# A two-layer hybrid decoder step on eight cores: another order of the attention stage's steps

## The chip, the cores and the metric

The kernel runs on all 8 cores of one Trainium2 chip, with no exchange between them. The metric is the device time of the slowest core, in microseconds (us). The names of the engines in the profile are PE (TensorE, matrix products; PEld its weight loads), DVE (VectorE), ACT (ScalarE), POOL (GpSimd) and SP (SyncE, which only issues transfers here).

## What is computed

Two layers over a residual stream of width 1024, for four prompts of 4096 rows and 128 decoding sequences of 8 rows. The reference, cut to one layer:

```python
def _layer(x, c, pos, attend, conv_prev, p):
    mod = jnp.dot(jax.nn.silu(c), p['w_ada']) + p['b_ada']
    sh_a, sc_a, g_a, sh_f, sc_f, g_f = [m[:, None, :] for m in jnp.split(mod, 6, axis=-1)]
    h = _rmsnorm(x, p['g_attn']) * (1 + sc_a) + sh_a
    q, k, v, zu, zv = jnp.split(h @ p['w_in'], IN_SPLITS, axis=-1)
    q = _rope(_rmsnorm(q.reshape(b, t, N_HEADS, HEAD_DIM), p['g_q']), pos)
    k = _rope(_rmsnorm(k.reshape(b, t, N_KV_HEADS, HEAD_DIM), p['g_k']), pos)
    a_out = attend(q, k, v, p['sinks'])          # window of 128, a sink per head
    u = jax.nn.gelu(zu)
    vg = _layernorm(jax.nn.gelu(zv).reshape(b, t, GMLP_GROUPS, GMLP_GW), p['ln_g'], p['ln_b'])
    s_out = _spatial_gate(u, vg, p['w_s'], p['b_s'])   # u * (causal 128x128 mixing of vg + b_s)
    x = x + g_a * (jnp.concatenate([a_out, s_out], axis=-1) @ p['w_out'])
    h = _rmsnorm(x, p['g_ffn']) * (1 + sc_f) + sh_f
    hu = h @ p['w_ffn_in']
    ext = jnp.concatenate([conv_prev.astype(hu.dtype), hu], axis=1)
    conv = p['conv_b'] + sum(p['conv_w'][j] * ext[:, j:j + t] for j in range(CONV_W))
    gate, up = jnp.split(conv, 2, axis=-1)
    x = x + g_f * ((jax.nn.silu(gate) * up) @ p['w_ffn_out'])
```

## The kernel before

**Split and stages.** Each core takes half of one prompt, 16 blocks of 128 rows with 3 blocks of halo ahead of them, and 16 of the decoding sequences as one more block of 128 rows: 20 columns of blocks. The residual stream stays in the chip's memory (XT, f32, features on partitions). Each layer has an attention stage, block by block, and then an FFN stage in three passes. The attention weights of a layer fit at once; modulation weights (w_ada) are streamed through two buffers during attention.

**Blocks and tiles.** The attention stage walks over blocks (Blk). Two neighbouring blocks make a tile (Tile) for what is done 256 rows wide: squares and norm sum (sq, nrm), scaling and modulation (xr on VectorE, h on ScalarE, four parts), the gelu projections (zv for each block, u in two halves for the tile), and the output projection w_out in four groups (wo) with four residual additions (xadd). The first block of each layer only gives keys and values. In what follows a block's number is its place among the others; the first block of a tile (`first`) has an odd number and the last (`last`) an even one.

**An order written out by hand.** `layer_flow` writes one list of steps (kind, block or tile, number), and all five engines walk through this one list, each doing its own part of a step and skipping those in which it has none. Each engine's queue is in order, so moving a step moves its instructions on every engine that has a part in it, waits included. The kinds that the text speaks of:

- sc: scores on PE (two key blocks, arg 0 and 1), exponential on ACT (L826). The second scores wait for the first exponential, since there is one pair of banks.
- mask: probabilities times a 0/1 mask on DVE (L1004). pv: probs x v on PE (L597). on: normalisation of the output on DVE (L1011 to L1016).
- to: transposes of the block's head output on PE (L620) and its copy to mixT on ACT (L861). z: spatial mixing on PE (L628, L630), gate (times u) to mixT on DVE (L1037). The two write different banks of the PV pair, and the next block's pv waits for both.
- wo: two 128-column groups of w_out over a tile (16 matmuls, L444). The first waits for ACT's copy and DVE's gate of the tile's last block. xadd: gated residual addition on DVE (L1049).
- qkv: projection of the block after next on PE, squares and v copy on ACT (L835, L841). ss: sum of squares on DVE (L1020), root on ACT (L845, L846). qn: head norm on DVE (L1025). rope: rotary work on POOL (L1240 to L1248). tqk: transposes of q and k on PE (L556), copy on ACT (L852).
- lnst: layer-norm statistics on DVE (L986, L992). lnr: their root on ACT (L819, L820). xh: the shift on DVE (L998), normalisation on POOL (L1263, L1265).
- ada: two blocks of modulation columns on PE, the issue of the next weights' load on POOL (L1182). mod: every fourth one's sum on DVE (L954).
- fq, fn, fs: squares, norm root and scaling for the first FFN pass, in the last two blocks of the stage.

nrm, zv, u, tqk, wo and bias share two PSUM banks in turn (`ring`); each waits until the one before the last has been read (`ring_free`). Gelu and Exp/Ln need different activation tables, loaded (ACT_TABLE_LOAD) when the function changes. In the order before, a pair of blocks has for PE: (even) sc.1, qkv, ada, pv, tqk, wo.3, to, z; (odd) sc.0, wo.0, sc.1, qkv, ada, pv, tqk, nrm, wo.1, to, z, zv, zv, u, u; (even) sc.0, wo.2, sc.1.

Of the kernel before, what the change touches and what calls it, by code (L numbers as in the profile page):

```python
# [86 lines left out]
def layer_flow(l):  # L87
# [32 lines left out]
    steps += stats(tiles[0]) + [("xh", B, 0) for B in tiles[0].full] + [("tqk", blks[0], 0)]  # L120
    for i, B in enumerate(blks):
        T, attn = B.T, not B.kv_only
# [9 lines left out]
        if tail == 2:  # L132
            steps += [("kv", None, 0)]
        if first and T.idx > 0:
            steps += [("xh", X, 0) for X in T.full[1:]]
        steps += [("fq", None, q)] if f is not None else []
        steps += [("sc", B, 0)] if attn else []
        steps += [("wo", before, p) for p in h1]
        steps += [("fn", None, q)] if f is not None else []
        steps += [("mask", B, 0), ("sc", B, 1)] if attn else []  # L140
        steps += [("xadd", before, p) for p in h1]
        if last:
            steps += xs[2]
        if i == 0:
            steps += [("wst", l, 0), ("bias", l, 0), ("bias", l, 1)]
        steps += [("qkv", proj, 0)] if proj else []
        if l == 0 or i > 1:
            steps += ada(2 if l == 0 and i < 11 else 1, B)
        if first and after2:
            steps += [("sq", after2, 0)]  # L150
        steps += [("mask", B, 1), ("pv", B, 0)] if attn else []
        if last:
            steps += xs[3]
            steps += [("lnst", after.full[0], 0)] if after else []
        steps += [("tqk", blks[i + 1], 0)] if i + 1 < len(blks) else []
        if first and after2:
            steps += [("nrm", after2, 0)]
        steps += [("on", B, 0)] if attn else []
        steps += [("ss", proj, 0)] if proj else []
        steps += [("wo", before, p) for p in h2]  # L160
        if last and after:
            steps += [("lnst", X, 0) for X in after.full[1:]] + [("lnr", after, 0)]
        steps += [("qn", proj, 0), ("rope", proj, 0)] if proj else []
        steps += [("to", B, 0)] if attn else []
        steps += [("fs", None, q)] if f is not None else []
        steps += [("xadd", before, p) for p in h2]
        if last and after:
            steps += [("xh", after.full[0], 0)]
        steps += [("z", B, 0)] if attn else []
        if first and after:  # L170
            g = gelus(after)
            steps += g[0:1] + xs[0] + g[1:2] + xs[1] + g[2:]
# [1342 lines left out]
```

## Time and profile before

| | |
|---|---|
| time, median of 3 runs | 1880.96 us (1878.59 to 2090.29) |
| the profiled execution | 1875.95 us, span 1874.4 us on its slowest core, core 6 |
| spans of the 8 cores | 1863.2 to 1874.4 us |
| attention stage, layer 0 and 1 | about 75 to 458 us, about 1025 to 1364 us |
| TensorE busy | 1605.5 us, 86% |
| VectorE, ScalarE, GpSimd busy | 1129.0, 995.3, 691.4 us |

All rows are of core 6 of the profiled execution. "L" and a number is a line of the kernel. A group names engine, line, operation, what it writes and reads with its shapes, and how many; in a timeline the first two numbers are its start and its length in us, and the bracket at the end is how long the engine had been idle before it and what released it. Ends of matmuls are modelled, so that neighbouring groups can overlap a little.

### The profile page before, as it was taken

The page shows a single profiled execution, that of the slowest core. Times are in us where ns is not written, and L with a number is a line of the kernel's source. Part 1 is how long each engine was busy: PE and PEld are TensorE (multiplying, and loading weights), DVE is VectorE, ACT ScalarE, POOL GpSimd, SP SyncE. Part 2 cuts the span into 40 slices and gives each one's busy share as a digit, 9 for nine tenths or more (in the row PEclk, how much of TensorE's full clock was granted, in tenths as well). Part 3 has the DMA queues.
Part 4 walks back from the last instruction along what each step waited for, and adds up shares of the span by engine and source line. Part 5 has one row for each costly group of instructions (what it writes and reads, how often), then busy time and mean ns, then how long its engine had stood idle before and what let it go on. Part 6 is the DMA issues. An engine that isn't in the chain of part 4 may idle for free.

```text
span 1874.4 us, 32580 instructions; the slowest of 8 cores (1863.2 to 1874.4 us)
## 1 busy us (share of the span) xinstructions
PE 1605.5 (86%) x11517; PEld 1015.2 (54%) x11572; DVE 1129.0 (60%) x2227; ACT 995.3 (53%) x1792; POOL 691.4 (37%) x951
## 2 busy tenths in 40 slices
PE   1477788776999999999996778778599999999998
PEld 1255555554555555555553455555466666656665
DVE  0244555654995499559922555456489649946972
ACT  2265556544665366447713656655466636644760
POOL 2244454460542154125412445345144315412530
PEclk9988899997999999999998889999799999999999
DMA  9982331151955295528395012102367649665835
GB/s 165 207 206 48 67 57 35 24 68 24 162 98 98 44 148 100 102 48 141 68 168 101 12 35 35 23 13 26 65 113 128 104 112 156 106 107 116 143 75 126
DMA packets 66381, 172.23 MB, mean 92 GB/s; under 512 B 12960, under 2 KB 31904, under 8 KB 65712
## 3 DMA queue, kind: packets, MB, share of 16 engines
q0 software_dynamic: 48224, 142.86, 46.2%
q1 hardware_dynamic: 18000, 27.29, 5.0%
q8 instruction: 98, 1.61, 0.3%
q14 instruction: 59, 0.48, 0.1%
HBM read 301.47 MB, written 11.49 MB: 167 GB/s over the span
## 4 chain that ended last, share of the span: by engine, by line
PE 75%; DVE 9%; ACT 6%; issue 4%; DMA 4%; another core or an unknown queue 1%; DVEq 0%; ACTq 0%; POOL 0%; SPq 0%; POOLq 0%
PE ps_ring L444 26%; PE ps_qkv L444 18%; PE ps_pv L685 16%; PE ps_scores L444 12%; DMA sb_XT<-xT 2%; ACT sb_OV L730 2%; DVE sb_OV L986 1%; ACT L826 1%; ACT sb_OV L790 1%; ACT sb_OV L826 1%; DMA sb_OV<-w_ffn_out 1%; DVE sb_XT L1049 1%; DVE sb_OV L1020 1%; DMA sb_OV<-w_ada 1%
## 5 line engine op out<-in xcount | busy, mean ns | idle before, releaser
L444 PE MATMUL ps_ring<-sb_OV 128*128 128x256 bf16 (+5 forms) x3604 | 549.0, 312 | 90.0 <-DVE sb_OV L1037 73.5
L444 PEld LDWEIGHTS ps_ring<-sb_OV 128*128 128x128 bf16 x3624 | 357.2, 103 | 257.7 <-issue 103.5
L1279 POOL TENSOR_TENSOR sb_OV<-sb_OV 128x368 bf16<-128x368 f32 (+2 forms) x264 | 260.6, 988 | 525.8 <-ACT sb_OV L897 525.0
L444 PE MATMUL ps_qkv<-sb_OV 128*128 128x370 bf16 (+4 forms) x1981 | 359.1, 336 | 20.5 <-issue 8.7
L685 PE MATMUL ps_pv<-sb_OV 128*128 128x368 bf16 (+2 forms) x2112 | 345.3, 325 | 12.8 <-DVE sb_XT L1125 7.6
L444 PEld LDWEIGHTS ps_qkv<-sb_OV 128*128 128x128 bf16 x2016 | 200.2, 101 | 167.0 <-issue 49.6
L685 PEld LDWEIGHTS ps_pv<-sb_OV 128*128 128x128 bf16 x2112 | 207.1, 98 | 148.3 <-issue 17.8
L444 PE MATMUL ps_scores<-sb_OV 128*128 128x370 bf16 (+2 forms) x1408 | 241.5, 324 | 0.0
L444 PEld LDWEIGHTS ps_scores<-sb_OV 128*128 128x128 bf16 x1408 | 137.4, 98 | 89.8
L892 ACT ACTIVATE sb_OV<-ps_scores,sb_small 128x368 f32<-128x368 f32 (+2 forms) x176 | 117.1, 666 | 107.9 <-PE ps_scores L444 107.9
L892 ACT ACTIVATE sb_OV<-ps_ring,sb_small 128x368 f32<-128x368 f32 (+2 forms) x176 | 117.0, 666 | 102.3 <-PE ps_ring L444 102.3
L1125 DVE SCALAR_TENSOR_TENSOR sb_XT<-ps_pv,sb_MOD,sb_XT 128x368 f32<-128x368 f32 (+2 forms) x80 | 48.6, 611 | 186.4 <-PE ps_pv L685 186.4
L892 ACT ACTIVATE sb_OV<-ps_qkv,sb_small 128x368 f32<-128x368 f32 (+2 forms) x176 | 117.0, 666 | 81.7 <-PE ps_qkv L444 81.7
L1004 DVE TENSOR_TENSOR sb_OV<-sb_OV,sb_msk 128x1024 bf16<-128x1024 bf16 x74 | 55.3, 747 | 150.2 <-ACT sb_OV L826 150.2
L1240 POOL TENSOR_TENSOR sb_OV<-sb_OV 128x640 f32<-128x640 f32 (+1 forms) x39 | 58.4, 1496 | 235.3 <-DVE sb_OV L1025 235.3
L897 ACT ACTIVATE sb_OV<-sb_OV 128x368 f32<-128x368 f32 (+2 forms) x264 | 133.9, 509 | 0.1
L826 ACT ACTIVATE sb_OV<-ps_scores 128x1024 bf16<-128x1024 f32 x74 | 75.5, 1021 | 87.2 <-PE ps_scores L580 87.0
L1141 DVE SCALAR_TENSOR_TENSOR sb_OV<-ps_scores,sb_small,sb_OV 128x368 f32<-128x368 f32 (+2 forms) x176 | 107.4, 610 | 12.9 <-ACT sb_OV L892 9.4
L1141 DVE SCALAR_TENSOR_TENSOR sb_OV<-ps_ring,sb_small,sb_OV 128x368 f32<-128x368 f32 (+2 forms) x176 | 107.3, 610 | 12.8 <-ACT sb_OV L892 9.6
L1141 DVE SCALAR_TENSOR_TENSOR sb_OV<-ps_qkv,sb_small,sb_OV 128x368 f32<-128x368 f32 (+2 forms) x176 | 107.4, 610 | 9.9 <-ACT sb_OV L892 6.3
L1143 DVE SCALAR_TENSOR_TENSOR sb_OV<-ps_ring,sb_small,sb_OV 128x368 f32<-128x368 f32 (+2 forms) x176 | 107.8, 613 | 6.2
L1143 DVE SCALAR_TENSOR_TENSOR sb_OV<-ps_scores,sb_small,sb_OV 128x368 f32<-128x368 f32 (+2 forms) x176 | 107.8, 612 | 6.2
(131 smaller groups left out, 1722.5 us busy)
## 6 DMA issues: line engine op xcount, KB each, us to landing
sb_OV<-w_ffn_in POOLq DMA_DIRECT2D x132, 512.0 KB, 5.8
sb_OV<-w_ffn_out POOLq DMA_DIRECT2D x48, 704.0 KB, 8.8
sb_OV<-w_ada POOLq DMA_DIRECT2D x48, 512.0 KB, 7.2
sb_XT<-xT SPq DMA_DIRECT2D x10, 1024.0 KB, 22.6
yT<-sb_XT SPq DMA_DIRECT2D x2, 2944.0 KB, 14.2
sb_OV<-w_in POOLq DMA_DIRECT2D x4, 1024.0 KB, 28.4
sb_OV<-w_out POOLq DMA_DIRECT2D x2, 2048.0 KB, 37.0
sb_OV<-w_in POOLq DMA_DIRECT2D x2, 1536.0 KB, 45.3
```

The lines of the kernel that those rows point to most:

```text
L444: ins = e.matmul(out, a, b, start=i == 0, stop=i == len(pairs) - 1)
L685: ins = e.matmul(PS[4 + u % 2][:, 0:B.OW], WD[n % NWD][:, f, :], actT[:, f, o:o + B.OW], start=f == 0, stop=f == NF - 1)
L730: e.activation(hA[T.par][:, :, 0:T.W], XT[:, :, T.t0:T.t0 + T.W], AF.Square).then_inc(*ACT_SQ.up(T.n))
L826: e.activation(P[:, arg, :, :], S[:, :, :], AF.Exp, scale=0.125)._wait_ge(*PE_SC.at((B.n, arg))).then_inc(*ACT_P.up((B.n, arg)))
L892: e.activation(conv[half][A.turn(v) % NCV][:, 0:B.OW], ps[:, 2:B.N], AF.Identity, bias=conv_bT[:, l, j:j + 1], scale=conv_wT[:, l, 2, j:j ...
L897: e.activation(cg, cg, AF.Silu)._wait_ge(*DVE_CONV.at((A.n, w, 0, 0))).then_inc(*ACT_SILU.up((A.n, w)))
L1004: e.tensor_tensor(p, p, m, ALU.mult)._wait_ge(*ACT_P.at((B.n, arg))).then_inc(*DVE_MASK.up((B.n, arg)))
L1125: e.scalar_tensor_tensor(xs, yb[:, 0:B.W], MOD[l][:, 40 + m, 0:1], xs, ALU.mult, ALU.add)._wait_ge(*PE_DOWN.at((A.n, u))).then_inc(*DVE_FX ...
L1141: e.scalar_tensor_tensor(dst, ps[:, 1:B.N - 1], conv_wT[:, l, 1, j:j + 1], dst, ALU.mult, ALU.add)._wait_ge(*ACT_CONV.at((A.n, v, half))). ...
L1143: e.scalar_tensor_tensor(dst, ps[:, 0:B.N - 2], conv_wT[:, l, 0, j:j + 1], dst, ALU.mult, ALU.add)._wait_ge(*DVE_CONV.at((A.n, v, half, 1) ...
L1240: e.tensor_tensor(qkn[:, c0:640], qkn[:, c0:640], gqk[:, c0:640], ALU.mult)._wait_ge(*DVE_QN.at(B.n)).then_inc(*POOL_ROPE.up((B.n, "g")))
L1279: e.tensor_tensor(actT[:, f, o:o + B.OW], conv[0][i][:, 0:B.OW], conv[1][i][:, 0:B.OW], ALU.mult)._wait_ge(*ACT_SILU.at((A.n, v))).then_in ...
```

## The change

It only touches the order. In `layer_flow`:

- In the first block of a tile, the tile's zv and u steps of the next tile stand ahead of to and z instead of behind them, and the statistics (lnst) of both its blocks stand between them; before, the statistics stood in the last block.
- In the same block both wo steps stand ahead of qkv and pv (before, the second stood behind nrm), its xadd follows pv, and sq stands ahead of the projection.
- ACT's copy of the transposed heads is a step of its own, mix. For a first block it is put behind the next block's sc.0; for a last block it stands right behind z.
- lnr and the first xh of the next tile stand in the last block behind the first exponential and the residual addition.
- tqk stands ahead of the second mask and pv in every block.
- In a last block z (mixing and gate) stands ahead of the second xadd, and ahead of fs in the last two blocks.
- ss stands ahead of on.

PE's list for a pair is then: (even) sc.1, qkv, ada, tqk, pv, wo.3, to, z; (odd) sc.0, wo.0, sc.1, wo.1, qkv, ada, tqk, pv, nrm, zv, zv, u, u, to, z; (even) sc.0, wo.2, sc.1.

```diff
--- before.py
+++ after.py
@@ -118,6 +118,7 @@
     for B in blks[0:2]:
         steps += [("qkv", B, 0), ("ss", B, 0), ("qn", B, 0), ("rope", B, 0)]
     steps += stats(tiles[0]) + [("xh", B, 0) for B in tiles[0].full] + [("tqk", blks[0], 0)]
+    unmixed = None
     for i, B in enumerate(blks):
         T, attn = B.T, not B.kv_only
         first, last = B is T.blks[0], B is T.blks[-1]
@@ -131,45 +132,56 @@
         xs = [[(k, after2, j) for k in ("xr", "h")] if after2 else [] for j in range(4)]
         if tail == 2:
             steps += [("kv", None, 0)]
+        long = first and not last
         if first and T.idx > 0:
             steps += [("xh", X, 0) for X in T.full[1:]]
         steps += [("fq", None, q)] if f is not None else []
         steps += [("sc", B, 0)] if attn else []
+        steps += [("mix", unmixed, 0)] if unmixed else []
+        unmixed = None
         steps += [("wo", before, p) for p in h1]
         steps += [("fn", None, q)] if f is not None else []
+        if last and after:
+            steps += [("lnr", after, 0)]
         steps += [("mask", B, 0), ("sc", B, 1)] if attn else []
         steps += [("xadd", before, p) for p in h1]
+        if last and after:
+            steps += [("xh", after.full[0], 0)]
         if last:
             steps += xs[2]
+        if first and after2:
+            steps += [("sq", after2, 0)]
         if i == 0:
             steps += [("wst", l, 0), ("bias", l, 0), ("bias", l, 1)]
+        if long:
+            steps += [("wo", before, p) for p in h2]
         steps += [("qkv", proj, 0)] if proj else []
         if l == 0 or i > 1:
             steps += ada(2 if l == 0 and i < 11 else 1, B)
+        steps += [("tqk", blks[i + 1], 0)] if i + 1 < len(blks) else []
+        steps += [("mask", B, 1), ("pv", B, 0)] if attn else []
+        if long:
+            steps += [("xadd", before, p) for p in h2]
         if first and after2:
-            steps += [("sq", after2, 0)]
-        steps += [("mask", B, 1), ("pv", B, 0)] if attn else []
+            steps += [("nrm", after2, 0)]
         if last:
             steps += xs[3]
-            steps += [("lnst", after.full[0], 0)] if after else []
-        steps += [("tqk", blks[i + 1], 0)] if i + 1 < len(blks) else []
-        if first and after2:
-            steps += [("nrm", after2, 0)]
+        steps += [("ss", proj, 0)] if proj else []
         steps += [("on", B, 0)] if attn else []
-        steps += [("ss", proj, 0)] if proj else []
-        steps += [("wo", before, p) for p in h2]
-        if last and after:
-            steps += [("lnst", X, 0) for X in after.full[1:]] + [("lnr", after, 0)]
+        if not long:
+            steps += [("wo", before, p) for p in h2]
         steps += [("qn", proj, 0), ("rope", proj, 0)] if proj else []
-        steps += [("to", B, 0)] if attn else []
+        if first and after:
+            g, st = gelus(after), [("lnst", X, 0) for X in after.full]
+            steps += g[0:1] + xs[0] + g[1:2] + st[0:1] + xs[1] + g[2:] + st[1:]
+        steps += [("to", B, 0), ("z", B, 0)] if attn else []
+        if long and attn:
+            unmixed = B
+        elif attn:
+            steps += [("mix", B, 0)]
         steps += [("fs", None, q)] if f is not None else []
-        steps += [("xadd", before, p) for p in h2]
-        if last and after:
-            steps += [("xh", after.full[0], 0)]
-        steps += [("z", B, 0)] if attn else []
-        if first and after:
-            g = gelus(after)
-            steps += g[0:1] + xs[0] + g[1:2] + xs[1] + g[2:]
+        if not long:
+            steps += [("xadd", before, p) for p in h2]
     assert not pairs_left
     for p in range(4):
         steps += [("wo", tiles[-1], p), ("xadd", tiles[-1], p)]
@@ -854,7 +866,7 @@
                     elif kind == "pv" and X.samp:
                         e.wait_ge(*OUT_GV.at(l))
                         e.activation(oS[0:65, :, :], PV[0:65, :, :], AF.Copy)._wait_ge(*PE_PV.at(X.n)).then_inc(*ACT_OS.up(l))
-                    elif kind == "to":
+                    elif kind == "mix":
                         B, T = X, X.T
                         if T.idx >= 2:
                             e.wait_ge(*PE_WO.at((T.n - 2, 3)))
```

## Rows read from the trace of the kernel before

**Rows 1.** The page: busy share of TensorE, and its busy tenths in 40 slices.

```profile
PE 1605.5 (86%) x11517; PEld 1015.2 (54%) x11572; DVE 1129.0 (60%) x2227; ACT 995.3 (53%) x1792; POOL 691.4 (37%) x951
...
PE   1477788776999999999996778778599999999998
```

**Rows 2.** Windows: length, busy us by engine (instructions), granted PE clock, DMA share, GB/s.

```profile
106.68:395.26 288.58, 227.50 (x2129) 156.03 (x2153) 150.60 (x381) 161.59 (x273) 138.58 (x203) 0.90 0.31 61
1042.11:1315.23 273.12, 214.22 (x1905) 145.76 (x1930) 147.41 (x377) 158.25 (x266) 133.69 (x194) 0.93 0.16 26
142.16:181.06 38.90, 30.16 (x281) 19.96 (x285) 18.13 (x47) 20.84 (x35) 17.80 (x26) 0.87 0.30 55
1400.00:1500.00 100.00, 100.00 (x642) 62.53 (x640) 80.24 (x133) 65.06 (x107) 40.97 (x51) 1.00 0.69 120
```

**Rows 3.** Timeline of TensorE over one pair of blocks in layer 1.

```profile
1110.41 2.55 PE L444 MATMUL ps_qkv<-sb_OV 128*128 128x512 bf16 x15 [0.17 <-issue]
...
1114.42 0.64 PE L597 MATMUL ps_pv<-sb_OV 128*128 128x65 bf16 x16 [1.08 <-DVE sb_OV L1004]
...
1117.30 0.38 PE L620 MATMUL ps_pv<-sb_idb,sb_OV 128*128 128x128 bf16 x4 [0.21 <-DVE sb_OV L1016]
...
1118.05 0.40 PE L630 MATMUL ps_pv<-sb_OV 128*128 128x128 bf16 x4
1118.38 0.39 PE L580 MATMUL ps_scores<-sb_OV 64*128 64x512 bf16 x2
1122.35 3.31 PE L444 MATMUL ps_ring<-sb_OV 128*128 128x256 bf16 x16 [3.57 <-DVE sb_OV L1037]
...
1131.45 1.05 PE L444 MATMUL ps_ring<-sb_OV,sb_ones 128*128 128x256 bf16 x8 [1.60 <-ACT sb_OV L730]
1132.33 1.91 PE L444 MATMUL ps_ring<-sb_OV 128*128 128x256 bf16 x16
...
1145.29 0.37 PE L580 MATMUL ps_scores<-sb_OV 64*128 64x512 bf16 x1 [1.05 <-ACT sb_OV L826]
```

**Rows 4.** Line L1037 (the gate): who waited for it, us and times.

```profile
  PE ps_ring L444: 73.5, 20
```

**Rows 5.** Timeline of VectorE ahead of the even block's gate, the same pair.

```profile
1117.80 0.86 DVE L986 BATCH_NORM_STATS2 sb_OV<-sb_OV 128x6 f32<-128x128 f32 x4
1118.76 0.38 DVE L992 BATCH_NORM_AGGREGATE sb_OV<-sb_OV 128x2 f32<-128x6 f32 x4
...
1119.77 0.87 DVE L1049 SCALAR_TENSOR_TENSOR sb_XT<-ps_ring,sb_MOD,sb_XT 128x256 f32<-128x256 f32 x2
1120.55 0.94 DVE L998 SCALAR_TENSOR_TENSOR sb_OV<-sb_OV 128x8 f32<-128x8 f32 x1
1121.42 0.68 DVE L1037 TENSOR_TENSOR sb_OV<-ps_pv,sb_OV 128x512 bf16<-128x512 f32 x1
```

**Rows 6.** Timeline of ScalarE, the same pair: norm root, copy of the heads, table load.

```profile
1119.18 0.21 ACT L819 ACTIVATE sb_OV<-sb_OV 128x8 f32<-128x8 f32 x1 [0.81 <-DVE sb_OV L992]
...
1134.50 0.60 ACT L861 ACTIVATE sb_OV<-ps_pv 128x512 bf16<-128x512 bf16 x1 [0.79 <-PE ps_pv L620]
...
1142.71 1.28 ACT L826 ACT_TABLE_LOAD   x1
```

**Rows 7.** Lines L1004 (mask), L998 (shift), ns min/median/max; timeline of GpSimd.

```profile
L1004 DVE TENSOR_TENSOR sb_OV<-sb_OV,sb_msk x74: 675/692/1306, 106.5 to 1338.0; 128x1024 bf16<-128x1024 bf16 x74
...
L998 DVE SCALAR_TENSOR_TENSOR sb_OV<-sb_OV x20: 152/936/1207, 86.0 to 1327.8; 128x8 f32<-128x8 f32 x17, 128x4 f32<-128x4 f32 x3
...
1124.58 1.74 POOL L1263 TENSOR_SCALAR sb_OV<-sb_OV 128x128 f32<-128x128 f32 x4
1126.40 1.27 POOL L1265 TENSOR_TENSOR sb_OV<-sb_OV 128x512 bf16<-128x512 f32 x1
```

**Rows 8.** Timeline of TensorE at the end of layer 0's attention stage.

```profile
449.62 5.21 PE L444 MATMUL ps_ring<-sb_OV 128*128 128x256 bf16 x32 [6.94 <-DVE sb_OV L1037]
```

**Rows 9.** Line L1182, loads of w_ada issued by GpSimd.

```profile
DMA to landing us min/median/max: 5.0/6.3/72.0
```

## The prediction

> **What bounds the kernel now.** I read the page's busy shares and slices first. TensorE is busy 86% of the span, and in the slices outside the two attention stages it stands at 9, while the two groups of 7s and 8s are the attention stages [rows 1]. So time can only be won in attention. Next I put the busy times in windows from one even block's second score matmul to a later one's: eight pairs of blocks in layer 0 (288.58 us) and eight in layer 1 (273.12 us). TensorE is idle there for 288.58 - 227.50 + 273.12 - 214.22 = 120.0 us, 7.5 us a pair, at a granted clock of 0.90 and 0.93, where the FFN window has no idle time and 1.00 [rows 2]. The lost clock is worth at most 0.10 x 288.58 + 0.07 x 273.12 = 48.0 us, 3.0 a pair. VectorE (298.0 us busy) and ScalarE (319.8 us) have room in 561.7 us: the stage is bound by hand-overs between engines.
>
> The timeline of one pair names them [rows 3]: 3.57 us before the w_out group that opens the odd block, waiting for the gate (L1037); 1.60 before the norm sums, for the squares; 1.05 before the second scores, for the exponential; 1.08 before probs x v, for the mask; 0.21 and about 0.33 of small ones. Together 7.84 of some 35 us. The group behind the 3.57 us takes 3.31 us where the same group takes 1.91 elsewhere: it runs at the lower of the clock's two levels after the idle time. The wait for the gate alone is 73.5 us over 20 cases [rows 4].
>
> **The change, part by part.** No arithmetic, transfer or table switch is added; each pair of blocks still has one run of gelus and one of exponentials, so two table loads. Everything is order.
>
> Gate ahead of the residual, statistics moved away. Ahead of the even block's gate VectorE now runs a second layer-norm statistic (0.86 + 0.38), the residual (0.87) and the layer-norm shift (0.94) [rows 5]. In the new order none is there: 3.05 us less. The gate would end at 1122.10 - 3.05 = 1119.05; the mixing it reads ends at 1118.45 [rows 3], and 0.68 for the gate itself gives 1119.15. Scores end at 1118.77 and w_out needs some 0.25 behind the gate, so the wait falls from 3.57 to about 0.6: 2.95 us saved.
>
> Both w_out groups ahead of the odd block's scores x v, squares ahead of the projection. The squares now run under a w_out group and the q/k/v projection (1.91 + 2.55 on TensorE) [rows 3]: the 1.60 us goes. Moved past it on VectorE is one residual, 0.87, which the norm's bank waits for; it has 2.55 us of projection as cover, and 0.87 a pair comes back if that is gone.
>
> Gelu projections ahead of the transposes and mixing, in the odd block. After the last gelu ScalarE needs its table load (1.28 us) [rows 6] and the exponential before the second scores can start. TensorE now has the transposes and mixing (1117.30 to 1118.45, 1.15) [rows 3] in that time as well as the scores and a w_out group: the 1.05 us goes.
>
> Transposes of q and k ahead of the mask. They take 0.3 us of the 1.08; the rest stays where the modulation sum (L954) stands before the mask on VectorE.
>
> These leave 7.84 - 2.95 - 1.60 - 1.05 - 0.30 = 1.9 us, about 2.1 with the new 0.2 waits between queues. What the trace doesn't show is what the new neighbours do to each other in the even block. Between its exponentials ScalarE now has the copy of the mixed heads (0.60) and the norm root (2 x 0.21) [rows 6], and the mask, queued behind the shift, waits for the second exponential. GpSimd's layer-norm work (1.74 + 1.27) now starts right behind the shift, so beside that mask; the mask takes 0.692 us at the median and 1.306 at most [rows 7], 0.61 more. Below nothing is excluded, since nothing gets shorter by it, unless the shift: it took 0.94 beside GpSimd's rotary work [rows 5] and 0.15 at the least [rows 7], and GpSimd now waits for it. The bounds are 0 and 0.60 + 0.42 + 0.61 = 1.63 us; I take the whole, because it all stands in the chain exponential, mask, scores x v, mixing, gate. So 3.8 us a pair remain: (7.5 - 3.8) x 16 = 59 us saved.
>
> The SBUF — State Buffer page of the Trainium skill, "Who interferes with whom", speaks against this part: a VectorE instruction with two SBUF inputs and a GpSimd one that reads SBUF can't share the port, and the later one blocks until the earlier is done. By that rule a full GpSimd instruction would be paid per collision. The trace agrees in kind, by the 0.94 us of the shift; the mask shows 0.61 at most.
>
> Clock. If the 3.57 us goes, the group behind it should run in 1.91 instead of 3.31: 1.40 x 16 = 22 us. Bounds 0 and the 48.0 above; early pairs lose more than the one group explains, and I leave that in.
>
> Ends of the stages. The first squares are moved the same way: 2 us over both layers. In the tails the gate now stands ahead of the FFN's scaling on VectorE. Before, TensorE waited 6.94 us for a gate behind that scaling at the end of layer 0 [rows 8]; now it gets one w_out group early, but the scaling starts later and the next banks wait for residuals that are still behind it. I take 0, with 4 us either way.
>
> The modulation weights' loads. GpSimd now issues them behind a layer-norm block in the even blocks, up to 1.74 + 1.27 = 3.0 us later [rows 7]; landing takes 6.3 us [rows 9] and the next use is a block, well over 10 us, away. Nothing, and up to 3 us a block in layer 0 if landing is late.
>
> Sum: 59 + 22 + 2 = 83 us. Against the profiled execution's 1875.95 us: 1793. The median shown is 5 us above it, so 1797 on the scale of the median.
>
> **The rivals.** (a) ScalarE becomes the pace in the gelu stretch. TensorE now goes straight from the norm sums to the gelu projections, whose third and fourth bank wait for a gelu that stands behind the norm's root, the head norms and the table load. If that load (1.28 us a pair) is uncovered, idle time is 5.1 us a pair, -38 us, and with the shorter gaps only half the clock comes back, -11: with the 2, 51 us, 1830. For it: ScalarE is strictly ordered and the load is in the chain. Against: two projections of eight wide matmuls each cover it, within a few tenths.
>
> (b) GpSimd beside VectorE. If mask and both scalings of the even block together wait out GpSimd's whole 3.0 us on the path, 48 us of the 83 go: 35 left, 1846, within 2%. For it: the shift's 0.94 us. Against: the mask's 1.306 us at most.
>
> (c) The lower clock, the one on the other side. Dense order is worth 3.7 us a pair, and the clock now loses 3.0. If the many small waits keep it low, the change is slower than before once more than 6.7 of some 35 us are lost, a granted clock below 0.81; the second pair of layer 0 has 0.87 [rows 2]. By over 2% (2.35 us a pair more) it needs about 0.76, and gives 1920 us or more. Against: both stages as wholes stand at 0.90 and 0.93 with all their waits.
>
> (d) The change doesn't do what it says: another wait, such as the transposes of q and k for the rotary work on GpSimd, takes the gate's place and the time stays within 2%, about 1865.
>
> **How the numbers follow.** Forecast 0.55 (1765 to 1815), (a) 0.24 (1815 to 1843), (b) 0.09, (c) 0.05, (d) 0.07. The forecast's low end is all new neighbours free (another 1.6 x 16 = 26 us) and some more clock. A 2% step, which is about what a measurement of this kernel can tell from no change, is 1843 and 1919. Forecast and (a) are faster by over 2%: 0.80 with a little of (b)'s near side. Same takes the rest of (b), (d) and a little of (c): 0.16; slower is the rest of (c): 0.04. The range takes in forecast and (a), 1765 to 1843.
>
> **What would show it.** Right: the pair windows at 29 to 32 us with a clock of 0.97 or more; waits of w_out on L1037 under 20 us in all; no wait on the squares; the next largest waits at the mask and at the ring's banks. Wrong: a wait of 1 us or more a pair of the ring's matmuls on ScalarE's gelus (a); masks and scalings above 1 us (b); a clock under 0.9 (c); the same 35 us pair with its wait elsewhere (d). The FFN windows should not move at all.

## The result and the profile after

The changed kernel takes 1785.64 us (median of 4, 1783.46 to 1787.0), against 1881.88 us in the same session: ratio 0.9493, 95% interval 0.9474 to 0.9512. The forecast was 1797 in a range of 1765 to 1843. The profiled execution took 1787.0 us, 88.95 less than the 1875.95 from which the sum was made, where 83 were forecast. The rest of the difference of the medians, 96.2, is how the two profiled executions stand to their medians. In some executions, here one of the four of the kernel before, one half of the chip shows a lower clock and takes longer: ratios and intervals are without them, medians are of all executions, and where such executions were half of a kernel's only its ratio is given. The rows are of core 5. Line numbers are 12 higher than before for the same instruction, so the gate is L1049, the mask L1016.

The page, after (first row with PEld, DVE, ACT, POOL behind it):

```profile
span 1785.4 us, 32635 instructions; the slowest of 8 cores (1776.0 to 1785.4 us)
...
PE 1591.5 (89%) x11572; PEld 1008.8 (57%) x11572; DVE 1121.0 (63%) x2227; ACT 991.0 (56%) x1792; POOL 702.6 (39%) x951
...
PE   1378999859999999999996899987799999999998
```

Of the 7s of the attention stages [rows 1] many have become 8s and 9s. The same eight pairs per layer, in windows, after (columns as in [rows 2]):

```profile
104.81:352.80 247.99, 220.82 (x2152) 154.15 (x2153) 147.60 (x381) 159.44 (x272) 143.46 (x203) 0.94 0.39 75
996.51:1223.08 226.57, 205.57 (x1928) 142.13 (x1929) 146.01 (x369) 155.09 (x264) 140.78 (x194) 0.97 0.20 32
...
1300.00:1400.00 100.00, 100.00 (x641) 62.50 (x640) 84.74 (x143) 65.24 (x107) 44.87 (x56) 1.00 0.73 126
```

The pairs took 288.58 + 273.12 = 561.70 us and now take 474.56: 87.1 of the 89.0 us of the span. The last row is a window of layer 1's FFN stage, with no idle time at full clock, as before. Idle time in the pairs went from 120.0 to 48.2 us. VectorE's and ScalarE's busy time there hardly changed (298.0 to 293.6 and 319.8 to 314.5 us), and GpSimd's rose from 272.3 to 284.2; this is order alone.

One thing about the counts: before, 2129 + 1905 matmuls are recorded, after, 2152 + 1928. Most of the 46 missing ones are the sixteenth matmul of an `x15` group with 0.16 to 0.34 us of "issue" ahead of it, as in [rows 3]. They stood as waits without being any.

I added up the waits that the timeline of TensorE names inside these windows, by what ended them (us, and number of cases in 16 pairs):

| TensorE waited for | before | after | forecast of the change |
|---|---|---|---|
| gate | 50.7, 16 | 9.9, 16 | -47.2 |
| squares | 17.1, 12 | 0 | -25.6 |
| exponential | 18.6, 16 | 3.5, 4 | -16.8 |
| mask | 13.6, 12 | 14.7, 12 | -4.8 |
| normalised heads (on) | 8.2, 11 | 9.3, 6 | none named |
| w_ada load | 1.1, 1 | 4.1, 1 | 0 |
| other work of ScalarE | 0.9, 1 | 2.3, 3 | none named |
| "issue" (before: mostly the unrecorded matmuls) | 8.3, 33 | 2.0, 11 | |
| all | 118.4 | 45.9 | |

For the gate over the whole stage (who waited for L1049, us and times; before: [rows 4]):

```profile
L1049 DVE TENSOR_TENSOR sb_OV<-ps_pv,sb_OV x37: 659/692/693, 115.5 to 1258.3; 128x512 bf16<-128x512 f32 x37
its engine sat idle before it (us, times) until:
  PE ps_pv L642: 47.9, 35
who waited for it (us, times):
  PE ps_ring L456: 12.0, 19
```

VectorE, which was the late one, now waits for the mixing (L642) itself, 35 times of 37; before, it was never idle ahead of a gate. The fall from 73.5 to 12.0 us is not all gain: in the tails of the stages another 17.1 us, in 3 cases, now stand under the residual additions' line (L1061) instead. TensorE in a block with modulation, with the longest wait for the mask that is left in the pairs:

```profile
1109.32 0.55 PE L456 MATMUL ps_pv<-sb_scT,sb_OV 128*128 128x17 bf16 x16
1109.73 0.44 PE L568 MATMUL ps_ring<-sb_idb,sb_OV 128*128 128x128 bf16 x5
1112.18 0.65 PE L609 MATMUL ps_pv<-sb_OV 128*128 128x65 bf16 x16 [2.01 <-DVE sb_OV L1016]
1112.66 3.55 PE L456 MATMUL ps_ring<-sb_OV 128*128 128x256 bf16 x16
...
1117.04 0.39 PE L592 MATMUL ps_scores<-sb_OV 64*128 64x512 bf16 x2
1118.09 1.91 PE L456 MATMUL ps_ring<-sb_OV 128*128 128x256 bf16 x16 [0.66 <-DVE sb_OV L1049]
```

VectorE at the same place:

```profile
1109.91 0.30 DVE L966 TENSOR_TENSOR sb_MOD<-ps_pv,sb_small 128x136 f32<-128x136 f32 x1 [1.59 <-PE ps_pv L456]
1110.25 1.19 DVE L970 TENSOR_TENSOR sb_MOD<-sb_MOD,sb_small 128x136 f32<-128x136 f32 x1
1111.36 0.68 DVE L1016 TENSOR_TENSOR sb_OV<-sb_OV,sb_msk 128x1024 bf16<-128x1024 bf16 x1
```

And GpSimd, with the layer norm's scalings and its addition:

```profile
1107.90 2.03 POOL L1275 TENSOR_SCALAR sb_OV<-sb_OV 128x128 f32<-128x128 f32 x4 [4.57 <-DVE sb_OV L1010]
1110.01 1.26 POOL L1277 TENSOR_TENSOR sb_OV<-sb_OV 128x512 bf16<-128x512 f32 x1
```

The modulation sum (L966, L970) stands ahead of the mask on VectorE and waits 1.59 us for its matmuls. Its second half then takes 1.19 us beside GpSimd's addition. So the mask ends late, scores x v waits 2.01 us, and the w_out group behind that runs in 3.55 us instead of 1.91. The group behind the gate's 0.66 us is at 1.91.

### The profile page after: what moved, and what is told of

It reads as the page before. It is cut to its first block, busy times and chain, and to the rows that moved or that the text cites. A ratio compares the mean times of both kernels' runs of the same rounds, so it can differ in the third digit from the quotient of the medians.

```text
span 1785.4 us, 32635 instructions; the slowest of 8 cores (1776.0 to 1785.4 us)
## 1 busy us (share of the span) xinstructions
PE 1591.5 (89%) x11572; PEld 1008.8 (57%) x11572; DVE 1121.0 (63%) x2227; ACT 991.0 (56%) x1792; POOL 702.6 (39%) x951
## 4 chain that ended last, share of the span: by engine, by line
PE 80%; DVE 6%; DMA 5%; ACT 4%; issue 3%; another core or an unknown queue 1%; POOL 1%; DVEq 0%; ACTq 0%; SPq 0%; POOLq 0%
PE ps_ring L456 27%; PE ps_qkv L456 19%; PE ps_pv L697 17%; PE ps_scores L456 12%; DMA sb_XT<-xT 2%; ACT sb_OV L802 1%; DMA sb_OV<-w_ffn_out 1%; DMA sb_OV<-w_ada 1%; DMA sb_OV<-w_ffn_in 1%; PE ps_pv L609 1%; PE ps_pv L456 1%; DVE sb_OV L1016 1%; PE ps_scores L592 1%; DVE sb_OV L1097 1%
## 5 line engine op out<-in xcount | busy, mean ns | idle before, releaser
L456 PE MATMUL ps_ring<-sb_OV 128*128 128x256 bf16 (+5 forms) x3624 | 540.5, 307 | 46.1 <-DVE sb_XT L1061 17.1
L456 PEld LDWEIGHTS ps_ring<-sb_OV 128*128 128x128 bf16 x3624 | 349.9, 101 | 214.6 <-issue 69.0
L1252 POOL TENSOR_TENSOR sb_OV<-sb_OV 128x640 f32<-128x640 f32 (+1 forms) x39 | 63.3, 1624 | 139.9 <-DVE sb_OV L1037 139.9
L1275 POOL TENSOR_SCALAR sb_OV<-sb_OV 128x128 f32<-128x128 f32 x148 | 82.5, 564 | 82.2 <-DVE sb_OV L1010 82.2
L757 ACT ACTIVATE sb_OV<-sb_OV,sb_MOD 128x256 bf16<-128x256 f32 (+1 forms) x152 | 80.7, 587 | 59.5 <-DVE sb_OV L948 56.1
## 6 DMA issues: line engine op xcount, KB each, us to landing
sb_OV<-w_out POOLq DMA_DIRECT2D x2, 2048.0 KB, 36.8
```

The costliest lines, as they stand in the source:

```text
L456: ins = e.matmul(out, a, b, start=i == 0, stop=i == len(pairs) - 1)
L757: ins = e.activation(hA[T.par][:, k, 0:T.pw], tmp[j % 2][:, c, 0:T.pw], AF.Identity, bias=MOD[T.l][:, k, 0:1], scale=MOD[T.l][:, 8 + k, 0:1])
L1252: e.tensor_tensor(qkn[:, c0:640], qkn[:, c0:640], gqk[:, c0:640], ALU.mult)._wait_ge(*DVE_QN.at(B.n)).then_inc(*POOL_ROPE.up((B.n, "g")))
L1275: ins = e.tensor_scalar(zg, zg, lnr[:, B.b, j:j + 1], lnb[:, B.b, j:j + 1], ALU.mult, ALU.add)
```

## The experiments

Times are medians beside a median of the kernel before in the same session; "after" is 1785.64 us. For the squares and the second w_out group only ratios are given; rows with the squares or the transposes put back are of core 5.

### One part alone on the kernel before: the gate's place

```diff
+        steps += [("z", B, 0)] if attn and last else []
         steps += [("fs", None, q)] if f is not None else []
         steps += [("xadd", before, p) for p in h2]
...
-        steps += [("z", B, 0)] if attn else []
+        steps += [("z", B, 0)] if attn and not last else []
```

> The kernel before with one edit: in the last block of a tile the mixing step (z) stands ahead of the FFN scaling, the residual addition and the layer-norm shift. Theory (the late gate and the clock it costs carry the gain): 0.87 + 0.94 us less ahead of the gate, so the 3.57 us wait of w_out on the gate becomes about 1.8 in each of some 17 pairs, and part of the 1.4 us of low clock behind it goes: 30 to 50 us less, ratio 0.973 to 0.984. Rival (the gate only hides another wait; the gain comes from the gelu and w_out moves): ratio 0.995 to 1.0.

Measured: 1849.03 us, ratio 0.9819 (0.9744 to 0.9894), 30 us less than its 1879.43. The wait for the gate is 31.7 us in 19 cases, from 73.5 in 20 [rows 4]; 17.1 us of the difference have only moved to the residual additions' line (L1050) in the tails. In the pairs it fell from 50.7 to 28.5 us.

### The gate put back in the changed kernel

```diff
-        steps += [("to", B, 0), ("z", B, 0)] if attn else []
+        steps += [("to", B, 0)] if attn else []
         if long and attn:
             unmixed = B
+            steps += [("z", B, 0)]
...
             steps += [("xadd", before, p) for p in h2]
+            steps += [("z", B, 0)] if attn else []
```

> The changed kernel with the gate put back behind the residual additions (and the FFN scaling in the last two blocks) in the last block of a tile; the statistics stay where the change put them. Theory: the gate is 0.87 us later, the wait on it 0.66 + 0.87 = 1.5 us, 15 us more over 17 pairs; with the clock falling behind it up to 24 more: 1800 to 1825 us, ratio 0.957 to 0.970. Rival (the move of the statistics alone did it): no difference, ratio 0.949 to 0.951.

Measured: 1788.16 us, ratio 0.95 (0.9439 to 0.9561): 2.5 us more than after, not told from nothing. The part that gave 30 us alone is worth next to nothing here. In the changed kernel VectorE sat idle ahead of the pairs' 16 even-block gates, waiting for the mixing, 14.3 us in all. Here the residual (L1063) runs in that time. Ahead of 12 of the 16 no idle time is left, so the residual does delay them, but by little. VectorE in one such pair:

```profile
1093.38 0.86 DVE L1063 SCALAR_TENSOR_TENSOR sb_XT<-ps_ring,sb_MOD,sb_XT 128x256 f32<-128x256 f32 x2
1094.16 0.68 DVE L1051 TENSOR_TENSOR sb_OV<-ps_pv,sb_OV 128x512 bf16<-128x512 f32 x1
```

TensorE behind that gate, and who waited for the gate over the whole stage:

```profile
1095.09 1.91 PE L458 MATMUL ps_ring<-sb_OV 128*128 128x256 bf16 x16 [1.06 <-DVE sb_OV L1051]
```

```profile
who waited for it (us, times):
  PE ps_ring L458: 32.1, 20
```

No such wait in the pairs is longer than this 1.06 us, where the longest was 0.66, and all 16 together are 12.0 us where they were 9.9. 32.1 us over the stage looks like much beside 12.0, but the 17.1 us of the tails, which stand under the residual additions in the changed kernel, stand under the gate here: 32.1 - 12.0 - 17.1 = 3.0 us.

### The statistics, norm root and shift put back in the changed kernel

```diff
-        if last and after:
-            steps += [("lnr", after, 0)]
...
-        if last and after:
-            steps += [("xh", after.full[0], 0)]
...
+            steps += [("lnst", after.full[0], 0)] if after else []
...
+        if last and after:
+            steps += [("lnst", X, 0) for X in after.full[1:]] + [("lnr", after, 0)]
...
-            steps += g[0:1] + xs[0] + g[1:2] + st[0:1] + xs[1] + g[2:] + st[1:]
+            steps += g[0:1] + xs[0] + g[1:2] + xs[1] + g[2:]
...
+        if last and after:
+            steps += [("xh", after.full[0], 0)]
```

> The changed kernel with both layer-norm statistics, the norm root and the shift put back to their old places in the last block (the gate stays ahead of the residual). Theory: the statistics are 2 x 1.24 us of VectorE in the chain mask, ss, on, qn, gate; one of them lies under a w_out group, the other delays the gate by 1.2 us: 1.2 x 17 = 21 us more, with the clock up to 24 more: 1806 to 1830 us, ratio 0.960 to 0.972. Rival (VectorE has room, the gate's place was all): ratio 0.949 to 0.953.

Measured: 1802.82 us, ratio 0.9581 (0.9521 to 0.964), 17 us more than after and a little less than the 1806 to 1830 expected. In the pairs the wait for the gate is 17.1 us instead of 9.9, and the wait for the normalised heads 20.1 instead of 9.3, while the mask's fell from 14.7 to 10.0. So more of what came back stands at the heads than at the gate, and the expectation named only the gate.

### The same part alone on the kernel before

The inverse edit of the one above, on the kernel before; the gate stays behind the residual.

> The kernel before with one part of the change: the layer-norm statistics, norm root and shift are taken away from ahead of the gate and put where the change has them; the gate stays behind the residual. Theory A (gate's place and statistics' place are two ways to the same gain): 0.86 + 0.38 + 0.94 = 2.2 us of VectorE's work leave the queue ahead of the gate, so the wait of 3.57 us falls to about 1.4; 16 x 2.2 = 35 us, with some clock back 35 to 50: 1830 to 1845 us, that is as much as the gate's place alone gave (33 us) or more. Theory B (the two parts are independent, and this one is worth what its undoing cost in the new order, 17 us): about 1863 us, with a gate wait of 2.5 us or more.

Measured: 1837.51 us, ratio 0.9767 (0.975 to 0.9784), 43 us less than its 1880.85. In the pairs the wait for the gate falls from 50.7 to 26.0 us, 1.5 a pair where 2.2 left the queue. Against that the wait for the mask rose from 13.6 to 18.0. VectorE of this run, with the shift L997 and the mask L1003:

```profile
1088.34 0.15 DVE L997 SCALAR_TENSOR_TENSOR sb_OV<-sb_OV 128x8 f32<-128x8 f32 x1
...
1090.91 1.71 DVE L1003 TENSOR_TENSOR sb_OV<-sb_OV,sb_msk 128x1024 bf16<-128x1024 bf16 x1
```

GpSimd at the same time:

```profile
1088.68 2.04 POOL L1262 TENSOR_SCALAR sb_OV<-sb_OV 128x128 f32<-128x128 f32 x4 [7.67 <-DVE sb_OV L997]
1090.80 1.27 POOL L1264 TENSOR_TENSOR sb_OV<-sb_OV 128x512 bf16<-128x512 f32 x1
```

GpSimd's addition ends at 1092.07. The mask, 0.69 us alone, began at 1090.91 and ended at 1092.62, 0.55 behind it. Nine masks of this run meet the addition and take 1.04 to 1.71 us. In the changed kernel it is five, and in the rows above the modulation sum's second half met the addition instead.

### Both put back at once in the changed kernel

The gate's and the statistics' edits together.

> The changed kernel with both parts undone at once: the gate behind the residuals, and statistics, norm root and shift back where they were before. Undone singly they cost 2.5 and 17 us. Theory A (either part alone covers the wait for the gate, so the second is nearly free once the first is there): undone together they bring the old wait of about 3 us back and cost 35 to 55 us, 1820 to 1840 us. Theory B (independent): 2.5 + 17 = 20 us, 1805 us, with a gate wait of 1.5 us or less per pair.

Measured: 1844.44 us, ratio 0.9812 (0.9787 to 0.9836): 59 us more than after, where singly they cost 2.5 and 17, and a little more than the 35 to 55 expected of overlapping parts. The wait for the gate in the pairs is 40.6 us of the old 50.7. TensorE in a modulation block, with the group behind it at the lower clock again:

```profile
1100.07 3.57 PE L460 MATMUL ps_ring<-sb_OV 128*128 128x256 bf16 x16 [2.85 <-DVE sb_OV L1053]
```

So the two parts are, at the gate, two ways to the same gain. Counted from this kernel, the gate's place alone (the kernel with the statistics put back) is worth 1844.44 - 1802.82 = 42 us, the statistics alone 56, and both together 59. In the pairs the wait for the gate falls from 40.6 to 17.1, 12.0 and 9.9 us. Either part takes most of VectorE's work from between mixing and gate; the second finds little left.

### The gelu projections put back behind the mixing

```diff
+        steps += [("to", B, 0), ("z", B, 0)] if attn else []
         if first and after:
             g, st = gelus(after), [("lnst", X, 0) for X in after.full]
             steps += g[0:1] + xs[0] + g[1:2] + st[0:1] + xs[1] + g[2:] + st[1:]
-        steps += [("to", B, 0), ("z", B, 0)] if attn else []
```

> The changed kernel with the transposes and the mixing of the odd block put back ahead of the gelu projections (the heads' copy stays behind the next exponential). Theory: TensorE then meets the transposes some 0.7 us before the heads are normalised, and the 1.05 us wait for the exponential behind the table load returns: up to 1.75 us a pair, 18 to 30 us more, 1803 to 1816 us, ratio 0.958 to 0.966. Rival (TensorE's order inside the odd block is slack): 1783 to 1789 us, ratio 0.949 to 0.951.

Measured: 1812.3 us, ratio 0.964 (0.9618 to 0.9662), 27 us more than after. The list of TensorE's waits (us, times, longest):

```profile
PE ps_pv L632 <- DVE sb_OV L1028: 24.7, 23, 2.2
PE ps_scores L592 <- ACT sb_OV L838: 24.3, 18, 2.9
PE ps_pv L609 <- DVE sb_OV L1016: 17.6, 14, 2.7
```

After, the first two are 11.0 in 8 cases and 10.4 in 7. This order covers two waits, not one: the exponential (+13.9) and the normalised heads ahead of the transposes (+13.7). Together they are 27.6 us, the whole of the 27.

### Squares, the second w_out group, transposes of q and k put back, one each

```diff
-        if first and after2:
-            steps += [("sq", after2, 0)]
...
-        if long:
-            steps += [("wo", before, p) for p in h2]
...
-        steps += [("tqk", blks[i + 1], 0)] if i + 1 < len(blks) else []
```

Three kernels, each with one of these taken out and the same steps put in again where they stood before: sq behind ada; wo behind on, with its xadd behind rope; tqk behind pv.

> The changed kernel with the squares of the next tile but one put back behind the projection and the modulation matmuls. Theory: the squares (1.9 us on ScalarE) then stand behind the head squares and the v copy, and the norm sums wait some 1.9 us for them in each odd block: 32 us more, 1812 to 1825 us, ratio 0.964 to 0.971; more if the clock falls behind that wait. Rival (the 1.60 us of before were a wait that something else would fill): under 8 us more, ratio below 0.955.

> The changed kernel with the odd block's second w_out group put back behind the norm sums and its residual behind the head norm. The squares stay early. Theory: w_out was only moved work; mask and squares are ready by the time TensorE has done the projection alone, so nothing or up to 5 us more: 1785 to 1791 us, ratio 0.949 to 0.953. Rival (the group is the cover of squares and mask): 1 us or more a pair, from 1802 us, ratio from 0.958.

> The changed kernel with the transposes of q and k put back behind probs x v in every block. Theory: they fill 0.3 us of the wait for the mask, and only in the 10 blocks in which a modulation sum stands ahead of the mask: 3 to 5 us more, 1787 to 1792 us, ratio 0.950 to 0.953. Rival (their ScalarE copy, now later, holds up the bank of the gelu projections in each odd block): 0.5 us or more a pair, 8 us or more, ratio from 0.954.

Measured: squares 0.9604 (0.9585 to 0.9622), that is 21 us more than after (0.0111 x 1881). The second w_out group 0.9506 (0.9487 to 0.9524), nothing that can be told from zero. The transposes 1791.92 us, 0.952 (0.9501 to 0.9539), 6 us on the medians, at the edge of its interval. The list of waits with the squares back:

```profile
PE ps_ring L456 <- ACT sb_OV L742: 59.9, 17, 36.1
PE ps_pv L609 <- DVE sb_OV L1016: 18.2, 14, 2.6
```

The first is 38.8 us in 2 cases after, nearly all of it the opening of the kernel (36.5 at most): 21.1 us, the whole of the 21; 32 were expected. With the transposes back the wait for the mask is 22.1 us in 14 cases instead of 18.2.

The undoings, 59 + 27 + 21 + 6 = 113 us, are more than the 96 us that the whole change is worth. So these parts overlap too, and none of them has a share of its own. The later copy of the heads (mix) and the earlier ss were not undone alone.

### What the clock alone is worth

The kernel before, with 28 discarded matmuls of 256 columns issued in the wait for the gate, so that TensorE doesn't stand still there. The arithmetic that counts and the two waits, for the heads' copy and the gate, stay as they were; the wait for a free bank now stands ahead of them.

```diff
+                            ring_free(kind, X, arg)
+                            for d in range(28):
+                                e.matmul(bank_of(kind, X, arg)[:, 0:256], WOUT[:, d % 8, 0:128], WOUT[:, d % 8, 256:512], start=True, stop=True)
                             e.wait_ge(*ACT_MIX.at(T.full[-1].n))
                             e.wait_ge(*DVE_GATE.at(T.full[-1].n))
...
```

> The kernel before, with 28 matmuls of 256 columns whose results are thrown away put where TensorE waits for the gate (about 3.0 us of work in a 3.57 us wait), in front of each tile's first w_out group. The wait itself stays. Theory: the clock's fall behind the idle time is worth 1.4 us a pair on its own, so 16 x 1.4 = 22 us less, ratio 0.987 to 0.990, and the group behind takes 1.91 us, not 3.31. Rival A (the clock is the main part of the gain): 40 us or more less, ratio below 0.979. Rival B (the clock is nothing to it): ratio 1.0 or above.

Measured: 1849.28 us, ratio 0.9828 (0.9753 to 0.9903), 30 us less than its 1879.43 with not a microsecond of useful work moved, so between the 22 expected and the 40 of the rival. Its windows over the same pairs:

```profile
107.55:376.29 268.74, 232.84 (x2352) 169.26 (x2377) 149.55 (x381) 161.40 (x273) 139.21 (x203) 0.99 0.39 66
1022.22:1278.39 256.17, 222.72 (x2129) 160.82 (x2154) 147.19 (x377) 157.91 (x265) 133.30 (x193) 1.00 0.19 27
```

TensorE at the gate, the fillers and the w_out group:

```profile
1124.81 3.23 PE L639 MATMUL ps_ring<-sb_OV 128*128 128x256 bf16 x28
1128.09 1.91 PE L444 MATMUL ps_ring<-sb_OV 128*128 128x256 bf16 x16
```

The granted clock is 0.99 and 1.00 instead of 0.90 and 0.93, and the group behind the gate takes 1.91 us instead of 3.31. The pairs are 561.70 - 524.91 = 36.8 us shorter, inside the upper bound of 48.0.

### Going on: the modulation sum behind scores x v

The largest of the waits left is that for the mask behind the modulation sum. In the changed kernel, the sum moved on VectorE to just ahead of on, where it waits for scores x v, which writes to the same PSUM tile (ps_pv); in the second run, also no w_ada step in block 2 of layer 0, two steps being given to later blocks instead. The edit shown is the second's; in the first, `late` is `ada(2 if l == 0 and i < 11 else 1, B)`.

```diff
-            steps += ada(2 if l == 0 and i < 11 else 1, B)
+            late = ada(0 if l == 0 and i == 2 else 2 if l == 0 and i < 13 else 1, B)
+            steps += [s for s in late if s[0] == "ada"]
...
+        steps += [("mod", s[1], B) for s in late if s[0] == "mod"]
         steps += [("on", B, 0)] if attn else []
...
+                        e.wait_ge(*PE_PV.at(arg.n))
```

> The changed kernel with the sum of the modulation columns (VectorE) put behind probs x v, just ahead of the output's normalisation, where it waits for probs x v to be done; before, it stands ahead of the second mask. Theory: the mask then no longer waits for TensorE's modulation matmuls, and the waits of 1.4 to 2.0 us ahead of probs x v, with the low clock of the w_out group behind them (3.5 us for 1.9), go in the 10 blocks that have such a sum: 11 to 30 us less, 1755 to 1775 us, ratio 0.934 to 0.944. Rival (probs x v then waits for the second exponential or GpSimd instead): 1783 to 1788 us, ratio 0.949 to 0.951.

> The same, and no modulation matmuls in the second attention block of layer 0 (the blocks up to number 12 take two instead of those up to 10), since TensorE waits there 4.1 us for a w_ada load that shares the transfers with the residual stream's own loads. Theory: that wait and the low clock after it (0.77 in the first pair) go: 4 to 8 us less than the kernel with the late sum alone, ratio lower by 0.002 to 0.004. Rival (the next block waits for the same load instead): no difference.

Measured: 1767.46 us, ratio 0.9394 (0.9374 to 0.9413), and 1760.46 us, ratio 0.9353 (0.9337 to 0.9369). Both beat the changed kernel, by 18 and 25 us. Windows of the first:

```profile
105.13:343.78 238.65, 217.26 (x2152) 151.81 (x2153) 149.06 (x381) 159.19 (x272) 149.68 (x203) 0.95 0.39 77
985.49:1204.69 219.20, 202.33 (x1929) 141.39 (x1929) 144.25 (x369) 155.10 (x264) 144.05 (x194) 0.98 0.20 32
```

And of the second:

```profile
107.67:337.48 229.81, 213.40 (x2153) 150.79 (x2154) 147.00 (x381) 158.82 (x272) 149.84 (x203) 0.97 0.39 78
978.55:1199.59 221.04, 204.09 (x1929) 141.63 (x1930) 144.11 (x369) 154.82 (x264) 143.78 (x194) 0.98 0.20 32
```

In the first, the waits for the mask in the pairs fall from 14.7 to 0.8 us, some of it given back at the normalised heads (9.3 to 11.2) and at w_ada loads (4.1 to 6.1). All waits fall by 9.0 and busy time by 426.39 - 419.59 = 6.8. The second takes away the wait for the load in the first pair, which falls from 37.6 to 29.4 us, in part because one step's matmuls (about 1 us) now stand in later pairs; all pairs together are 7.0 us shorter.

## Why the prediction held, and where its steps failed

**The bound, the place, the direction: right.** 87.1 of 89.0 us came out of the pairs, and the FFN's window has no idle time before or after. One slip of the sum: 1793 + 5 is 1798, not 1797.

**The total of the waits: near, by two errors that cancel, which is luck.** Forecast 59; measured 118.4 - 45.9 = 72.5, of which 6.3 are the "issue" entries, so 66. But the step "leave 7.84 - 2.95 - 1.60 - 1.05 - 0.30 = 1.9 us" took one pair for the average, 94.4 us in 16. The gate, the squares, the exponential and the mask together gave 50.7 + 17.1 + 18.6 + 13.6 - 9.9 - 3.5 - 14.7 = 71.9. The pair shown has a squares' wait; 4 of the 16 have none, and where there is one it averages 1.4, not 1.60. The mean wait for the gate is 3.17, not 3.57. Against this stood "I take the whole" for the new neighbours, 1.63 x 16 = 26 us. Of it at most some 6 show at the mask (4.8 forecast off, 1.1 more measured) and 1.1 at the normalised heads.

**Gate: 0.6 us forecast, 9.9 / 16 = 0.62 measured.** The step counted all 3.05 us on VectorE as the gate's and was right as a sum. It did not ask which of them was needed. With 2.2 of them gone the wait is already 12.0 / 16 = 0.75 us, and then the gate's own place is worth 2.5 us, while alone it gives 30.

**Squares: 1.60 us goes, right in kind.** Measured 17.1 in the pairs; put back, 21 us in all. **Gelu projections: the exponential's 1.05 goes, right; what the step left out** is that they also cover the normalised heads, half of the 27 us. Without them that wait rises, to 23.1 us in the pairs from the 8.2 of before; I put that down to the w_out group that stood ahead of it before and is now ahead of scores x v, which no run shows by itself. **Transposes: 0.3 us,** 4.8 in 16 pairs, against 6 us when put back; the wait for the mask as a whole did not fall, as the modulation sum holds it.

**"The mask takes ... 0.61 more": right in kind, rare.** Of 74 masks the median is 0.692 as before. Five of them, all behind a modulation sum, meet GpSimd's addition (L1277) and take 1.03 to 1.70 us. That is 3.6 us in all, where 16 x 0.61 = 9.8 were put in. In two more blocks the addition meets the second half of the modulation sum (0.78 and 1.19 us for 0.30). The shift's step, "unless the shift", came out: 0.16 us instead of 0.94.

```profile
L1010 DVE SCALAR_TENSOR_TENSOR sb_OV<-sb_OV x20: 153/156/462, 84.6 to 1224.6; 128x8 f32<-128x8 f32 x17, 128x4 f32<-128x4 f32 x3
...
L1016 DVE TENSOR_TENSOR sb_OV<-sb_OV,sb_msk x74: 676/692/1698, 104.6 to 1245.4; 128x1024 bf16<-128x1024 bf16 x74
```

Beside GpSimd's four scalings (L1275) the mask took 0.68 to 0.85 us, and there GpSimd paid: the four took up to 3.07 us, where they take 1.74 alone. GpSimd:

```profile
1024.59 3.07 POOL L1275 TENSOR_SCALAR sb_OV<-sb_OV 128x128 f32<-128x128 f32 x4 [4.29 <-DVE sb_OV L1010]
```

VectorE at the same time:

```profile
1024.32 0.68 DVE L948 TENSOR_TENSOR sb_OV<-sb_XT,sb_OV 128x512 f32<-128x512 f32 x1
1024.92 0.68 DVE L1016 TENSOR_TENSOR sb_OV<-sb_OV,sb_msk 128x1024 bf16<-128x1024 bf16 x1
1025.53 0.68 DVE L948 TENSOR_TENSOR sb_OV<-sb_XT,sb_OV 128x512 f32<-128x512 f32 x1
```

A collision can cost more than the 1.306 us by which the prediction bounded it: the mask took 1.698 in the changed kernel and 1.71 with the statistics alone moved. The Trainium skill, SBUF — State Buffer, "Who interferes with whom", has the later of the two blocked until the earlier is done. The trace agrees: beside the addition, which had begun first, VectorE waited, and in the rows just shown VectorE had begun first and the scalings took 1.33 us longer.

**Clock: 22 us forecast.** Busy time in the pairs fell by 441.72 - 426.39 = 15.3 us, and the matmuls that were not recorded before are some 6.3 more, by the "issue" entries: 22. The filler run shows that full clock was worth 36.8 us there, and 0.94 and 0.97 that part of it is still out: "early pairs lose more than the one group explains, and I leave that in" held. The clock of 0.97 or more that was named as a sign of being right came in layer 1 alone.

**"Nothing" for the modulation weights' loads: wrong.** In the first pair of layer 0 TensorE waits 4.09 us:

```profile
127.37 0.58 PE L456 MATMUL ps_pv<-sb_scT,sb_OV 128*128 128x17 bf16 x16 [4.09 <-DMA sb_OV<-w_ada]
127.80 0.69 PE L568 MATMUL ps_ring<-sb_idb,sb_OV 128*128 128x128 bf16 x5
128.28 1.09 PE L609 MATMUL ps_pv<-sb_OV 128*128 128x65 bf16 x16
```

Before, the same matmuls began at 127.76, after a wait of 1.09. The load landed no later; the work ahead of it came sooner. The cause is not the issue behind GpSimd's block, as the step feared. The pair takes 37.5 us, the only one longer than before (35.5), and loses clock behind the wait. Leaving out that step gives it back.

**Ends of the stages: 2 + 0 forecast, 1.9 measured** (89.0 - 87.1), in part by luck: what comes ahead of the first pair is 1.9 us shorter, the stretch between the two layers' pairs 3.1 shorter, and what follows the last pair 3.1 longer. In the tails the waits of 6.94 and 8.15 us for the gate became waits of 5.61 and 8.28 for the residuals, which the step had named as the risk.

**The rivals.** (a) ScalarE's gelus: the ring waits for them 1.1 + 0.8 us in all; excluded. (b) GpSimd beside VectorE: it happens, up to 1 us at a time, in modulation blocks; 14.7 us at most with the mask. (c) The lower clock: 0.94 and 0.97; the worst waits left still bring it. (d): no.

## What to carry to other kernels

A wait that several instructions cause together is one gain. Undo parts singly and together before you credit any: here the two undoings cost 2.5 and 17 us, and both at once 59. Sum waits over all repetitions rather than multiplying one of them, and leave unrecorded instructions out. A transfer that was just in time is late once the work ahead of it is faster.

## What was not expected of the hardware

The clock has a price of its own: discarded matmuls in a wait made the kernel 30 us faster. Waits far shorter than the 3.57 us of [rows 3] can bring the lower level too: behind waits of 1.72, 2.01 and 2.85 us a w_out group of 16 took 3.54, 3.55 and 3.57 us, where behind 0.66 and 1.06 us it took 1.91. The length of the last wait does not settle it: with the statistics alone moved, nine w_out groups stand behind a wait of 1.72 us, and four of them took 1.91 us; with the sum moved, a group took 3.26 behind 0.66 us that followed on a wait of 1.27. Where VectorE and GpSimd meet, either can be the one that waits: the addition of two tensors stretched VectorE's mask from 0.69 to 1.71 us, while four scalings went from 1.74 to 3.07 us beside VectorE's work and left its mask at 0.68.
